# Bias-table loads placed in the second value half, ScalarE's query and gate copies put ahead of a weight split, last squares and stores divided

**Profiler page.** The page is one execution under the profiler, slowest core; times in us unless marked ns, Lnnn a source line. Parts: engine busy times, 40 slices in busy tenths (PEclk is TensorE's granted clock), DMA queues, the critical chain, the costliest instruction groups (busy, mean ns, idle before and its releaser), DMA issues.

```text
span 476.1 us, 6239 instructions; the slowest of 8 cores (463.9 to 476.1 us)
## 1 busy us (share of the span) xinstructions
PE 450.2 (95%) x2218; PEld 373.6 (78%) x2218; DVE 338.8 (71%) x636; ACT 270.7 (57%) x407; POOL 87.2 (18%) x44
## 2 busy tenths in 40 slices
PE   7999999999999999999899987999998999999992
PEld 6888888898877777887677865887887997878871
DVE  2697745271379989998899976447875565578893
ACT  4757755161365556664476465556845444487872
POOL 0000000007014556564465630000000000000000
PEclk9999999999999999999999997999999999999998
DMA  7678853432158999869998799626148335889912
GB/s 195 179 242 234 225 167 90 135 112 88 45 177 252 290 307 286 282 227 275 300 308 292 236 245 213 199 70 241 44 116 247 140 122 202 268 291 298 361 55 90
DMA packets 36476, 96.98 MB, mean 204 GB/s; under 512 B 4636, under 2 KB 6940, under 8 KB 36444
## 3 DMA queue, kind: packets, MB, share of 16 engines
q1 hardware_dynamic: 35724, 94.45, 65.4%
q10 hardware_dynamic: 720, 2.11, 1.5%
HBM read 94.97 MB, written 1.58 MB: 203 GB/s over the span
## 4 chain that ended last, share of the span: by engine, by line
PE 63%; DMA 11%; DVE 11%; ACT 5%; issue 4%; POOL 3%; SPq 1%; DVEq 0%; ACTq 0%; POOLq 0%
PE bank L1232 17%; PE bank L1234 17%; PE bank L1236 17%; DMA w_raw<-w_stream 10%; DVE w_lo L917 6%; PE bank L1265 3%; POOL w_lo L599 3%; ACT w_hi L638 3%; PE bank L1344 2%; PE bank L1392 2%; DMA w_raw_own<-w_stream 2%; DVE W L1016 1%; PE bank L1311 1%; PE bank L1313 1%; PE bank L1312 1%
## 5 line engine op out<-in xcount | busy, mean ns | idle before, releaser
L638 ACT ACTIVATE w_hi<-w_raw 128x512 fp32r<-128x512 f32 (+2 forms) x141 | 111.7, 798 | 93.0 <-PE bank L1236 44.7
L917 DVE TENSOR_TENSOR w_lo<-w_raw,w_hi 128x512 fp32r<-128x512 f32 (+2 forms) x119 | 103.8, 882 | 65.9 <-ACT w_hi L638 65.4
L1232 PE MATMUL bank<-w_hi,hn_hi 128*128 128x512 f32 (+2 forms) x304 | 107.8, 389 | 5.5 <-POOL w_lo L599 4.6
L1234 PE MATMUL bank<-w_lo,hn_hi 128*128 128x512 f32 (+2 forms) x304 | 103.8, 376 | 0.0
L1236 PE MATMUL bank<-w_hi,hn_lo 128*128 128x512 f32 (+2 forms) x304 | 103.6, 375 | 0.0
L1232 PEld LDWEIGHTS bank<-w_hi,hn_hi 128*128 128x128 f32 x304 | 56.7, 190 | 21.1 <-POOL w_lo L599 8.4
L1234 PEld LDWEIGHTS bank<-w_lo,hn_hi 128*128 128x128 f32 x304 | 57.7, 190 | 11.1 <-issue 1.0
L1236 PEld LDWEIGHTS bank<-w_hi,hn_lo 128*128 128x128 f32 x304 | 57.6, 189 | 10.5
L599 POOL TENSOR_TENSOR w_lo<-w_raw,w_hi 128x1024 fp32r<-128x1024 f32 (+1 forms) x22 | 51.9, 2361 | 64.2 <-ACT w_hi L638 46.4
L1232 PE MATMUL bank<-hn_hi,w_hi 128*128 128x512 f32 x128 | 41.4, 400 | 1.7 <-DVE w_lo L917 1.7
L1234 PE MATMUL bank<-hn_lo,w_hi 128*128 128x512 f32 x128 | 41.2, 398 | 0.0
(11 more groups left out here) (193 smaller groups left out, 709.5 us busy)
## 6 DMA issues: line engine op xcount, KB each, us to landing
w_raw<-w_stream SPq DMA_DIRECT2D x57, 512.0 KB, 5.8
w_raw<-w_stream SPq DMA_DIRECT2D x81, 256.0 KB, 4.9
x_raw<-x_turned SPq DMA_DIRECT2D x15, 512.0 KB, 6.3
w_raw_own<-w_stream SPq DMA_DIRECT2D x14, 512.0 KB, 6.2
w_raw_out<-w_stream SPq DMA_DIRECT2D x12, 512.0 KB, 5.6
w_raw_early<-w_stream SPq DMA_DIRECT2D x9, 512.0 KB, 4.8
w_raw_idx<-w_stream SPq DMA_DIRECT2D x5, 512.0 KB, 6.1
xn_raw<-mem_rows ACTq DMA_DIRECT2D x4, 512.0 KB, 4.5
```

The lines of the kernel that those rows point to most:

```text
L638: act.activation(w_hi[:, n % NW, 0:w], raw, ACT.Copy).then_inc(s.w_high, 1)
L917: dve.tensor_tensor(dst, raw, hi.bitcast(F32), ALU.subtract).then_inc(s.w_low_dve, 1)
L1232: pe.matmul(d, hi, r, start=start, stop=False)
L1234: pe.matmul(d, hi, r, start=False, stop=False)
```

**Timings so far.**

| | before |
|---|---|
| time, median of 3 runs | 489.15 us (475.96 to 490.72) |
| the profiled execution's own time | 477.9 us |
| its span, slowest core (core 6) | 476.1 us |
| spans of the eight cores | 463.9 to 476.1 us |
| TensorE busy | 450.2 us (95%) |
| VectorE, ScalarE, GpSimd busy | 338.8, 270.7, 87.2 us |
| device memory read | 94.97 MB |

**Computes.**

```python
hn = rms_norm(h, g_norm)
aq, ak, av, bq, bk, bv, iq, ik, iw, cq, gate = split(hn @ w_in)
oa = sliding_window(aq, ak, av, sinks, rel_bias[:, :16])     # 16 heads, T5 bias by distance
ob = sparse(bq, bk, bv, top256(iq, ik, iw), rel_bias[:, 16:]) # 4 heads, the same kind of bias
oc = cross_attention(cq, mem_keys, mem_values)
h = h + (concat(oa, ob, oc) * silu(gate)) @ w_out
out = rms_norm(h, g_final)
```

**Change tried.** The 8 loads of the first half of `TA`, spread until now over ticks `T_3A + 45` to `T_3A + 59`, are issued together at `T_3B + 2`; the 8 of the second half follow at `T_3B + 4` and `T_3B + 5` (until now two a tick from `T_3B - 1`). The loads of `TB` run from `T_3B + 6` to `T_3B + 9`, and the masks and additions that read the tables move with them. In tick `T_3B` ScalarE copies both query banks and the last gate before it splits tile `T_3B + 3`. At the end the last 256 columns are squared and summed on VectorE, with the earlier sums folded in ahead of time, and one of four output stores is issued by ScalarE.

```diff
-CHOSEN_AT, BIAS_AT = T_3B + 1, [T_3B + 8, T_3B + 9, T_3B + 10, T_3B + 15]
+CHOSEN_AT, BIAS_AT = T_3B + 1, [T_3B + 9, T_3B + 10, T_3B + 12, T_3B + 15]
...
-TA_AT = [[T_3A + STEP * 9 + 2 * q for q in range(SHIFTS)], [T_3B - 1 + q // 2 for q in range(SHIFTS)]]
-MASK_AT = [T_3B - 3, T_3B + 4, T_3B + 6, T_3B + 10]
-TB_AT = [T_3B + 4 + q // 2 + q // 4 for q in range(SHIFTS)]
+TA_AT = [[T_3B + 2] * SHIFTS, [T_3B + 4 + q // 4 for q in range(SHIFTS)]]
+MASK_AT = [T_3B + 1, T_3B + 3, T_3B + 6, T_3B + 10]
+TB_AT = [T_3B + 6 + q // 2 for q in range(SHIFTS)]
...
-            for i in range(2):
-                for first, done in ((0, s.fin_act), (1024, s.fin_dve)):
-                    cols = slice(first + 512 * i, first + 512 * i + 512)
-                    sp.wait_ge(done, i + 1)
-                    sp.dma_start(out[:, cols], out_s[:, cols]).then_inc(s.out_stored, 16)
+            for first, done, count in ((1024, s.fin_dve, 1), (0, s.fin_act, 1), (1536, s.fin_dve, 2)):
+                cols = slice(first, first + 512)
+                sp.wait_ge(done, count)
+                sp.dma_start(out[:, cols], out_s[:, cols]).then_inc(s.out_stored, 16)
...
+            def own_gate(p):
+
+                act.wait_ge(s.w_used, pair_end(p))
+                act.activation(gsc[:, 1024 * (p - 2):1024 * (p - 1)], two[3 - p % 2], ACT.Silu, scale=rstd[:, OWN:OWN + 1])\
+                   .then_inc(s.own_evac, 1)
...
                 if n == T_3B:
                     query_high(0)
+                    query_high(1)
+                    own_gate(3)
                 if n + NW - 1 < TICKS:
                     high(n + NW - 1)
...
-                if n == T_3B:
-                    query_high(1)
-                for p in range(4):
-                    if n == pair_end(p):
...
+                if n == pair_end(2):
+                    own_gate(2)
...
-            for i in range(EARLY, len(FINAL)):
-                square_out(i)
+            square_out(EARLY)
...
+            act.wait_ge(s.fin_act, 2)
+            act.dma_start(out[:, 512:1024], out_s[:, 512:1024]).then_inc(s.out_stored, 16)
...
+            dve.wait_ge(s.sq_out, EARLY)
+            dve.tensor_reduce(fin[:, 0:1], fssq[:, 0:EARLY], AX.X, ALU.add).then_inc(s.fin_sum, 1)
+            dve.wait_ge(s.fin_sum, 1)
+            dve.tensor_scalar(fin[:, 1:2], fin[:, 0:1], 1.0, EPS * D, ALU.mult, ALU.add).then_inc(s.fin_sum, 1)
             for i in range(EARLY, len(FINAL)):
                 residual(i)
-            dve.wait_ge(s.sq_out, len(FINAL))
-            dve.tensor_reduce(fin[:, 0:1], fssq[:, :], AX.X, ALU.add).then_inc(s.fin_sum, 1)
-            dve.wait_ge(s.fin_sum, 1)
-            dve.tensor_scalar(fin[:, 0:1], fin[:, 0:1], 1.0 / D, EPS, ALU.mult, ALU.add).then_inc(s.fin_ms, 1)
+            a, z = FINAL[-1][0:2]
+            dve.wait_ge(s.h_ready, len(FINAL))
+            dve.wait_ge(s.fin_sum, 2)
+            dve.tensor_tensor_reduce(fin_junk[:, a:z], h_res[:, a:z], h_res[:, a:z], 1.0, fin[:, 1:2], ALU.mult, ALU.add,
+                                     fssq[:, EARLY + 1:EARLY + 2]).then_inc(s.fin_sum, 1)
+            dve.wait_ge(s.fin_sum, 3)
+            dve.wait_ge(s.sq_out, EARLY + 1)
+            carry()
+            dve.tensor_scalar(fin[:, 0:1], fssq[:, EARLY + 1:EARLY + 2], fssq[:, EARLY:EARLY + 1], 1.0 / D, ALU.add, ALU.mult)\
+               .then_inc(s.fin_ms, 1)
```

More of the change, by code:

```diff
@@ L750, in _ @@
                     last.then_inc(s.kz_ready, 1)
-                if n == T_3B:
-                    query_high(1)
-                for p in range(4):
-                    if n == pair_end(p):
[L756 to L765, removed]
+                if n == pair_end(0):
+                    act.wait_ge(s.w_used, n)
+                    act.activation(aq[:, :], two[3], ACT.Copy, scale=rs[:, 0:1]).then_inc(s.own_evac, 1)
+                if n == pair_end(1):
+                    act.wait_ge(s.w_used, n)
+                    act.activation(bcq[:, :, :].rearrange("p a b -> p (a b)"), two[2], ACT.Copy, scale=rs[:, 2:3]).then_inc(s.own_evac, 1)
+                if n == pair_end(2):
+                    own_gate(2)
                 if n == SILU_TABLE_AT:
```

**Effect.** New time over old: 0.9897, so faster.

| | before | after |
|---|---|---|
| median of all executions in the comparison (14 each) | 475.75 us | 472.27 us |
| ratio, after over before | | 0.9897, 95% interval 0.9869 to 0.9924 |
| profiled execution: span of the slowest core | 476.1 us (core 6) | 468.3 us (core 3) |
| spans of the eight cores | 463.9 to 476.1 us, mean 469.5 | 460.5 to 468.3 us, mean 463.9 |

What follows compares the result with a forecast made beforehand. With TensorE 95% busy, the prediction held that only its idle or slow time could be won: 3.9 + 2.5 + 2 + 1 - 2.5 = 6.9 us off 476, about 469 us, between 463 and 482.

Steps and rivals of the forecast that it cites:

- The wait for the last gate: TensorE's longest idle, 3.9 us, behind the split of tile T_3B + 3; with queries and gate moved ahead, nearly all goes.
- The clock: Granted clock of 0.87 over 23 us around the gate's idle costs about 3 us of matmul time; 2.5 us counted back.
- The weights of the first value half: Early TA loads hold SyncE 5.7 us and share full DMA; TensorE's 3.4 us of low-part waits shrink by about 2 us.
- The end: Kernel's end: one 0.40 us square leaves the chain, and a quarter of 1.81 us of store issues; together about 1 us.
- The burst of eight loads: Eight TA loads just before tile T_3B + 2, 0.6 us each to issue, delay it some 2 us; 2.5 us charged.
- The late probabilities: At T_3B + 3: ScalarE waits for the table before its first mask, so TensorE gets them late; within the burst's 2.5 us.

**Why the prediction came near the time, by a wrong main term.**

The main cause of the measured 1.0% is the placement of the table loads. Before, SyncE waited 5.7 us for TensorE at the first of the eight early loads of the sliding-window bias table, with the weight loads queued up behind it, and the DMA engines fell to 0.56 and 0.60 busy where they had been at 0.90. TensorE missed those weights later: it waited 3.5 us a core for low parts in this stage, and 1.2 with the change. With the placement of the table loads, masks and additions alone the kernel took 0.9882 of the time before (interval 0.9828 to 0.9935), which can't be told from the whole change (0.9897); with the eight early loads merely moved ten ticks on, so that SyncE's wait fell to 0.3 us while their bytes stayed in the stage, it took 0.9931 (0.9894 to 0.9969); with ScalarE's new order alone 0.9968, with an interval up to 1.0006. So the placement gains in two ways, about equal: counted from start to start of the matmuls, TensorE's pauses in the first value half were 6.2 us a core before, 3.9 with SyncE's wait gone and 1.6 with the loads' traffic gone from the stage too. The Trainium skill, "DMA: Bandwidth & Descriptors", in its section on the anatomy of one DMA, says that DMA engines do not themselves wait on semaphores and that the waiting is done by the issuing sequencer before dispatch. The trace agrees: the wait stands at SyncE, and the DMA share fell to 0.56 while it lasted.

The prediction was 469 us, a gain of 6.9 us over 476; measured were 4.9 us (0.9897 of 475.75 is 470.8). It summed 3.9 for the gate's wait, 2.5 for the clock, 2 for the weights and 1 for the end, less 2.5 for the burst of loads. Point by point:

- **The wait for the last gate, 3.9 us, "should go nearly whole".** This step failed. It went from a mean of 3.6 us a core to 3.3. The prediction named only the split of weight tile T_3B + 3 as standing ahead of the gate, and the change does move that one. But the split of tile T_3B + 2 stands ahead too, and in the kernel before it had started only at 284.87 us, itself after a wait for its load, while TensorE fell idle at about 285. The gate at 287.78 could thus come forward by some 1.3 us and no more. The rows that the prediction went by begin at 286 us, behind that split. With ScalarE's order alone the wait fell by 1.0 us and the time to 0.9968, with an interval that holds 1. In the whole change that gain was taken back, since tile T_3B + 2 itself came late (below).
- **The clock, 2.5 us back.** It failed with the first, since it hung on it. The granted clock from 270 to 293 us was 0.87 before and 0.85 after on the slowest cores, and on that core of the changed kernel matmuls ran at the lower level of 1.2 GHz for 6 us after the wait. That the clock comes back with the wait gone is shown: with the early loads put back into the first half of the values the wait for the gate vanished, and the clock was 1.00 on all eight cores. But a wait of this length did not lower it each time: on core 4 of the changed kernel the clock stayed at 1.00 with a wait of 3.2 us. The Trainium skill, "TensorE: Matmul & The Clock Gate", in its section on loop structure, warns that a long wait for a load between matmuls sends TensorE to its lower clock; here a wait of 3.1 us behind a ScalarE copy was followed by 6 us at 1.2 GHz, and with no such wait the clock stayed up.
- **The weights of the first value half, 2 us.** The mechanism was right and the term too small: waits for low parts fell from 3.5 to 1.2 us a core, and the two stages of the first half shrank by 3.5 and 1.3 us, of which 0.3 is the gate's. That is 4.5 us where 2 were counted. The prediction went by the waits as the profile gives them, from the modelled end of one matmul; from start to start the pauses fell by 4.2 us, from 6.2 to 2.0.
- **The end, 1 us.** Right in kind, too large by 0.4 us: the last stage went from 53.9 to 53.3 us.
- **The burst of eight loads, minus 2.5 us.** Rightly seen as a cost, but placed at the wrong consumer and too small. It was expected to delay weight tile T_3B + 2 by some 2 us and so to make the first probabilities late; yet eight loads at the prediction's own 0.6 us each are 4.8 us. They took SyncE 6.08 us on the slowest core; ScalarE waited 3.6 to 5.1 us for that tile on each core where it had waited 0.6 to 1.5 before, and it was the gate that stood behind it. Its price is measured, if roughly: with the eight loads back in the first half, ten ticks later than before, the kernel took 0.9778 of the time before against 0.9897, so 1.2% or 5.7 us, where the two intervals leave 0.2 to 2.1%. The slowest core of the changed kernel had lost as much: the gate's wait of 3.1 us and some 2.9 us at half clock over 6 us. On the mean of the eight cores the difference was 3.4 us. The late probabilities were real as a second chain underneath: with the burst moved behind tile T_3B + 2 the gate's wait vanished and a mean wait of 3.3 us for them came up in its place, and the one execution that can be compared took 0.990 of the time before, no better than the change.

So the time came out near by luck, because errors cancelled: of 6.4 us counted for the gate and its clock 0.3 came, against a first value half that gave 4.5 instead of 2, and a burst charged with 2.5 us whose cost was for the most part hidden in a stall that existed already. On the mean of the eight cores the change gave 4.5 us in the first half, 0.3 at the gate and 0.6 at the end, and lost 0.6 behind the gate. What stays open is how the burst's cost divides between issuing and bytes: the tile landed 3.6 us after its issue, where it had taken 6.8 before, which speaks for the issuing, but no run kept the eight issues and shrank their bytes.

**What to carry to other kernels.**

When a copy is moved ahead of one blocking instruction on an in-order engine, look at what stands ahead of it next and when that one started: it caps the gain. A semaphore wait on the engine that issues loads cost TensorE nothing where it stood here, but drained the prefetch and was paid 14 to 25 us later on the slowest core. So put such loads where their condition has long been met, and not as a burst ahead of a tile that something urgent stands behind. A stall that stays the same length after a change may be a new one with another cause; check what releases it.

**What the runs showed of the hardware.**

Eight small loads of 128 KB issued in a row took SyncE 5.00 to 6.62 us over all cores of three kernels, most of them 0.58 to 0.60 us each, and one weight load of four times their size 0.33 us where SyncE had stood idle before it: here the bytes did not set the price of issuing. A wait of 3.1 us was followed by 6 us at 1.2 GHz, so that the clock nearly doubled its cost. The length of the wait alone did not decide it: with ScalarE's order alone, core 1 waited 2.0 us and its next matmuls started 0.43 us apart until 287 us, while core 4 of the changed kernel waited 3.2 us and went on at 0.23 us apart.
